# Down matrices of the experts issued by ScalarE in a queue of its own

**Trace summary.** One profiled execution on the slowest core, in us unless ns is written; L12 is line 12 of the kernel. 1 busy time (PEld: TensorE's weight loads), 2 busy tenths in 40 slices (PEclk: granted clock), 3 DMA queues, 4 the chain that ended last, 5 costly groups with the idle time before them and its releaser, 6 DMA issues.

```text
span 1349.9 us, 30419 instructions
## 1 busy us (share of the span) xinstructions
PE 1207.8 (89%) x13325; PEld 765.4 (57%) x13325; DVE 470.4 (35%) x1160; ACT 280.3 (21%) x709; POOL 153.5 (11%) x211
## 2 busy tenths in 40 slices
PE   6998899977999999959998899998985999999991
PEld 4444345547777777735444344444544977777770
DVE  5577652252000000215355762237736000000024
ACT  2122243210000000012344532124410000000003
POOL 1211130001000000110122221111001000000101
PEclk9898899977999999989999899898975999999996
DMA  9400040078999999982000400104026999999964
GB/s 316 82 1 7 1 189 17 24 277 265 357 405 401 394 405 410 370 314 104 21 16 33 175 8 24 47 28 179 33 106 239 340 376 400 401 400 399 422 265 155
DMA packets 73428, 283.75 MB, mean 210 GB/s; under 512 B 20205, under 2 KB 21277, under 8 KB 65098
## 3 DMA queue, kind: packets, MB, share of 16 engines
q1 hardware_dynamic: 56190, 237.94, 46.0%
q0 software_dynamic: 9216, 31.11, 6.6%
q10 hardware_dynamic: 7884, 12.65, 2.6%
HBM read 257.20 MB, written 24.48 MB: 209 GB/s over the span
## 4 chain that ended last, share of the span: by engine, by line
PE 69%; issue 8%; DVE 7%; DMA 2%; POOL 2%; ACT 1%; POOLq 0%; ACTq 0%; DVEq 0%
PE bank L1174 26%; PE bank L1190 13%; PE bank L876 9%; PE bank L1100 6%; PE bank L1159 3%; PE bank L1033 2%; PE bank L1000 2%; PE bank L1009 2%; POOL slot L2163 1%; PE bank L1071 1%; PE bank L899 1%; DMA arena<-normed_rows,arena 1%; DMA arena<-expert_rows,arena 1%; PE bank L1111 1%; DVE h L2010 1%
## 5 line engine op out<-in xcount | busy, mean ns | idle before, releaser
L1174 PE MATMUL bank<-arena,slot 128*64 128x96 f32 x8192 | 352.0, 248 | 4.3 <-issue 4.2
L1174 PEld LDWEIGHTS bank<-arena,slot 128*64 128x64 f32 x8192 | 344.4, 138 | 9.5 <-issue 6.6
L876 PE MATMUL bank<-slot,xT 128*128 128x512 f32 x512 | 234.2, 613 | 3.3 <-DVE stats L1723 2.3
L876 PEld LDWEIGHTS bank<-slot,xT 128*128 128x128 f32 x512 | 98.3, 197 | 120.1 <-issue 115.8
L1984 DVE TENSOR_TENSOR arena<-arena,bank 128x384 f32<-128x384 f32 x32 | 17.7, 554 | 371.3 <-PE bank L1190 194.5
L1190 PE MATMUL bank<-slot,arena 128*32 128x512 f32 x1056 | 135.7, 594 | 0.0
L1100 PE MATMUL bank<-slot,normed 128*128 128x512 f32 x208 | 95.9, 613 | 3.6 <-issue 1.3
L1483 ACT COPY arena<-bank 128x512 f32<-128x512 f32 x48 | 28.1, 586 | 309.8 <-PE bank L1190 309.8
L1190 PEld LDWEIGHTS bank<-slot,arena 128*32 128x32 f32 x1056 | 36.9, 110 | 66.8 <-issue 64.4
L2201 POOL DMA_INDIRECT arena<-normed_rows,arena x32 | 29.3, 916 | 399.7 <-PE bank L1159 365.1
L1190 PE MATMUL bank<-xT,arena 128*32 128x512 f32 x480 | 71.6, 594 | 0.0
(11 more groups left out here) (196 smaller groups left out, 1162.9 us busy)
## 6 DMA issues: line engine op xcount, KB each, us to landing
slot<-in_moe_w SPq DMA_DIRECT2D x86, 2048.0 KB, 14.1
xT<-in_moe_w SPq DMA_DIRECT2D x10, 2048.0 KB, 16.5
slot<-in_w_in_odd SPq DMA_DIRECT2D x6, 2048.0 KB, 13.1
slot<-in_w_in_even SPq DMA_DIRECT2D x3, 2048.0 KB, 13.0
expert_rows<-arena ACTq DMA_DIRECT2D x32, 192.0 KB, 8.9
slot<-in_w_out_even SPq DMA_DIRECT2D x2, 2048.0 KB, 11.5
normed_rows<-arena POOLq DMA_DIRECT2D x8, 512.0 KB, 2.9
expert_rows<-arena ACTq DMA_DIRECT2D x32, 128.0 KB, 7.1
```

Of the source, the lines that this page charges most:

```text
L876: last = nc.tensor.matmul(b[o:o + wide, 0:n], xT[:, k, P * t + o:P * t + o + wide], w[:, k, 0:n], start=(k == 0), stop=(k == KC - 1))
L1174: last = nc.tensor.matmul(bank[o:o + 64, b, CAP * m:CAP * m + CAP], weights(w[par])[:, k, at_:at_ + 64], xgT[:, par, k, :], start=(k == 0) ...
```

**Timings so far.**

- median of 3 runs: 1355.79 us (1347.43 to 1357.05)
- profiled execution: 1352.01 us, span 1349.9 us
- TensorE matmul busy: 1207.8 us (89%)
- TensorE weight loads (overlap the matmuls): 765.4 us (57%)
- VectorE, ScalarE, GpSimd busy: 470.4, 280.3, 153.5 us
- mean granted TensorE clock: 0.934
- share of the chain that ended last: TensorE 69%, issue 8%, VectorE 7%, DMA 2%
- moved by DMA: 283.75 MB, mean 210 GB/s

**Reference program.**

```python
def hier_moe(x, w_group, b_group, w_expert, b_expert, w1, w3, w2):
    ...                       # a group and two of its four experts per row: gate is rows x 16
    for e in range(MOE_EXPERTS):                            # 16
        hid = jax.nn.silu(x @ w1[e]) * (x @ w3[e])          # 1024 -> 512, the up matrices
        y = y + gate[:, e:e + 1] * (hid @ w2[e])            # 512 -> 1024, the down matrix
    return y
```

**Change tried.** SyncE's loop over the experts loses the loads of down matrices from the fourth expert on. ScalarE issues each of them in its own queue, the one that carries the stores of the expert rows, after it has waited for the wave that last read the buffer and ahead of that wave's copy and stores. The first three down matrices and all up matrices stay in SyncE's queue. GpSimd's branch for a crowded expert, which is not taken with these inputs, gets one wait more.

```diff
--- before.py
+++ after.py
@@ -753,11 +753,6 @@
                             w1_load(l, ORDER[e + 2], e % 2)
                             sp.wait_ge(up_done[l], e + 1)
                             w3_load(l, ORDER[e + 2], e % 2)
-                        if e >= 2 and e % 2 == 0:
-                            for done in (e - 2, e - 1):
-                                if done + 3 < NE:
-                                    sp.wait_ge(down_done[l], last_wave(done))
-                                    w2_ring_load(l, done + 3)
 
                     sp.wait_ge(up_done[l], NE - 1)
                     for load in then[0:2]:
@@ -1475,9 +1470,17 @@
                 nc.scalar.activation(gsilu, bank[:, 2 + 2 * (e % 2), 0:4 * CAP], ACT.Silu)\
                   .then_inc(gsilu_done[l], 1)
 
+            def w2_ring_load(l, e):
+                act.dma_start(w2_ring[e % 3].rearrange("p (k n) -> p k n", k=4),
+                              moe_w2[l, ORDER[e]].rearrange("(k p) n -> p k n", p=P))\
+                   .then_inc(w2_in[l][e % 3], 16)
+
             def own_rows(l, p, part):
                 w = 3 * p + part
                 act.wait_ge(down_done[l], w + 1)
+                e = 2 * p + part - 1
+                if part > 0 and e + 3 < NE:
+                    w2_ring_load(l, e + 3)
                 if w >= 4:
                     act.wait_ge(y_stored[l][w % 4], 32 * (w // 4))
                 nc.scalar.copy(yrow[:, w % 4, :], bank[:, 6 + w % 2, :]).then_inc(yrow_ready[l], 1)
@@ -2223,6 +2226,7 @@
                 full = crowded(pool, l)
                 with pool.If(full):
 
+                    all_x_stored(pool, l)
                     pool.wait_ge(y_added[l], NE * NT + 1)
                     for t in range(NT):
                         pool.memset(upper_y[:, t, :], 0.0).then_inc(upper_in[l][t], 16)
```

**Outcome.** Run time went up by 0.53%.

| | before | after |
|---|---|---|
| median of the timed runs | 1354.69 us | 1360.55 us |
| lowest to highest | 1347.43 to 1357.05 us (6 runs) | 1358.45 to 1362.74 us (6 runs) |
| ratio after to before | | 1.0053, 95% interval 1.003 to 1.0077 |
| span of the profiled execution | 1349.9 us | 1358.9 us |

The account below looks back on a forecast made before the run. TensorE was taken to bound both expert stages, with the DMA engines nearly as full. Late stores less a faster gather summed to 0 to 4 us per stage, likeliest 1 us; forecast 1357 us, range 1347 to 1370 us.

Parts of the forecast that it names:

- Its sum: Both expert stages: late stores less a faster gather cost 0 to 4 us per stage, 1 us for the likeliest case.
- Up matrices keep their slack: Expert stages: up matrix used 28.8 us after issue, landing takes 15.4; 13 us of slack, so TensorE should not wait.
- most slices: Second expert stage: DMA engines nearly as full as TensorE, most slices of the stage moving 400 to 430 GB/s.
- Down matrices out of the line of the up matrices: Expert stages: down matrices no longer queue behind up matrices; coming earlier saves nothing, as nothing waits for them.
- The stores are the tight place: Expert-row stores stand behind two down matrices; gather and VectorE's additions must finish before the last expert's product, 7 us slack.
- 8 to 11 us reach the gather: Gather of first experts' rows: of 20 us for two down matrices, an estimated 8 to 11 us delays it.
- two matrices at half the rate: ScalarE's queue: two down matrices ahead of the stores, at half the DMA rate, take 20 us.
- The change hardly moves an issue in time: Expert stages: issue times hardly move, as ScalarE waits for the same wave SyncE did; only order of service moves.
- The gather runs faster when it is late: Gather of expert rows: once delayed, it runs faster because the load queue is emptying; no separate size given.
- The slower case, 1382 us: Both stages: whole 20 us reaches VectorE, last expert's product some 13 us late; slower by over 1% had chance 0.18.

**Why the prediction was nearly right, and which term was mis-sized.**

The main cause of the 7 us: the last stores of the first twelve experts' rows wait in ScalarE's queue behind two down matrices, so the gather of these rows starts 19.5 and 19.7 us late in the two stages, and the last expert's product waits on VectorE for those rows. TensorE then idles 4.7 and 1.6 us, and the stages end 5.1 and 2.6 us later. With only the stores of that one pair of experts put ahead of its two matrices, and all 13 down matrices still in ScalarE's queue, the kernel took 1352.92 us, a ratio of 1.0003 (0.9983 to 1.0023) where the change has 1.0053 (1.003 to 1.0077).

- **The time.** No real change was forecast, 1357 us within 1347 to 1370; the time was 1360.55 us. The change is slower beyond the uncertainty, by half a per cent: about 7 us where 1 us was forecast. The forecast held the band but not the size. Its sum was loose as well, as 1 us in each of the two stages gives 1357.8 us.
- **Up matrices keep their slack: right.** The prediction gave them 13 us to spare. They land after a median of 11.9 us, where the two of an expert took 14.2 and 15.4 us before, and the up products of the second stage idle 2.3 us instead of 1.5. (The DMA engines are less evenly full than "most slices" at 400 to 430 GB/s says: 16 of the 40 slices lie there.)
- **Down matrices out of the line of the up matrices come earlier, worth nothing: worth nothing was right, earlier was not.** They land after a median of 26.5 us in the second stage, where in SyncE's queue they took 16.5. One of them came to matter: when the rows were added after the last product, TensorE waited 2.86 us for the 16th expert's matrix, which took 20.4 us instead of 11.2, and the kernel took 1357.39 us.
- **The stores are the tight place, with 7 us of slack on VectorE: right.** The prediction named the stores, the gather, the additions and the last product, and that is the chain that ran late.
- **The term that failed: "8 to 11 us reach the gather".** 19.5 and 19.7 us did. The prediction took two matrices at half the rate, 20 us, and let about half of that be lost on the way, without a reason. By the matrices ahead of it alone, the last store took 15.1 and 16.6 us longer to land than before: it landed 0.6 and 0.7 us after the second matrix, which took 27.8 and 26.6 us from its issue. Half of the rate was not what ScalarE's queue got either: in 40 us of the second stage it moved 5.61 MB beside 10.50 MB of SyncE's.
- **"The change hardly moves an issue in time": wrong for the stores.** The rest of the lateness, 4.4 and 3.1 us, is that the last store was issued later within its stage. ScalarE was held at the issues before it; one pair of stores took 4.86 us to issue in the second stage, where no pair had taken over 1.81 us before. The prediction put this at nothing. The cost of both: the stages end 5.1 and 2.6 us later instead of 1 us each.
- **The gather runs faster when it is late: right.** In the second stage it took a median of 12.4 us from issue to landing instead of 18.6, and 19.7 us of lateness at its start were 13.5 us at its last row. With the slack on VectorE that became 4.9 us at VectorE's last product (15.9 against 11.0 us behind the start of the last up products) and 2.6 us at the end of the stage.
- **The slower case, 1382 us, had all 20 us reach VectorE.** The 20 us reached the gather; the faster gather, the slack on VectorE and one wave of down products that doesn't need the last expert's product took up most of it.

A gather that is late for another reason costs the same way: in the kernel before, held for two more stored waves, the time was 1371.29 us, a ratio of 1.0136 (1.0104 to 1.0167), and TensorE waited 9.9 and 6.0 us in the profiled execution, which at 1364.72 us was the fastest of the five. Moving only the two matrices that stand ahead of these stores gave 1357.19 us, a ratio of 1.0041 (1.0019 to 1.0062). What share of the full cost these two carry is not settled: in that run's profile the stages end 3.0 us later in all, against 7.7 us with all 13 moved, and its times are 5 us longer by the median.

The Trainium skill says on its page "DMA: Bandwidth & Descriptors", section "Issuing engines are not separate DMA queues", that transfers started by several engines run on the same 16 DMA engines and interleave, so that a second issuing engine saves only issue time. The trace agrees on the bandwidth: in 1235 to 1275 us the core moved 412 GB/s before and 415 GB/s after.

**What to carry to other kernels.**

A second queue gives no bandwidth where the DMA engines are full; it changes who stands behind whom. Before bulk loads are put into a queue that carries small transfers, follow each small transfer to its reader: here the last 256 KB of stores stood behind 4 MB of weights, and what read them had 7 us of slack. If the queue has to be shared, issue the small transfers first; here the loads had slack, and that alone gave back the whole cost.

**What the runs showed of the hardware.**

The two queues did not share the engines by halves. DMA queues of the kernel after, 1235 to 1275 us: packets, MB, share of the engines' time.

```profile
q1 hardware_dynamic: 724, 10.50, 61.7%
q10 hardware_dynamic: 1715, 5.61, 35.5%
```

SyncE's queue (q1) moved 10.50 MB in packets of 10.50 MB / 724 = 14.5 KB on average, ScalarE's (q10) 5.61 MB in packets of 3.3 KB. Both queues had a transfer issued and not yet landed in all of this stretch (SyncE's from 1210.6 to 1278.3 us, ScalarE's from 1184.4 to 1302.8); whether each of the 16 engines had work from both is not shown. The page of the Trainium skill named above says in "Queues, rings and completion order" that each DMA engine takes turns between its queues by packets. That fits the direction of these shares, not their size: equal turns of the profile's packets would give 4.4 to 1, measured is 1.9 to 1. Whether a packet of the profile is one of that page's is not shown here.

A full ScalarE queue also holds ScalarE itself. In the expert stages a pair of stores took 0.78 to 1.81 us to issue before, and up to 8.08 us after (at 1242.30 us). ScalarE's other work comes later by it: VectorE's products waited 10.7 us in all for ScalarE's silu in the second stage, where they had not waited for it before. TensorE did not wait for that, but the late stores had a part in the late gather (4.4 and 3.1 us of its 19.5 and 19.7). By itself the hold shows no cost: with the stores of one pair put first, a pair of stores still took up to 3.88 us to issue, and the ratio to the kernel before was 1.0003.

An idle stretch of TensorE of 4.67 us was followed by a granted clock of 0.56 over 3.5 us; after one of 1.64 us in the second stage it stayed at 1.00. The other runs agree: with the rows added after the last product, 2.86 us of idle time were followed by 1.00; with the gather held, 9.9 and 6.0 us were followed by 0.50 over 4 us each, which is the lower level, 1.2 GHz.
